# Branch A's attention with the exponentials stationary: v and a ones column moving, f32 transposes behind, and a new order of each step

**Trace summary.** One profiled execution on the slowest core, in us unless ns is written; L12 is line 12 of the kernel. 1 busy time (PEld: TensorE's weight loads), 2 busy tenths in 40 slices (PEclk: granted clock), 3 DMA queues, 4 the chain that ended last, 5 costly groups with the idle time before them and its releaser, 6 DMA issues.

```text
span 572.5 us, 10598 instructions; the slowest of 8 cores (564.9 to 572.5 us)
## 1 busy us (share of the span) xinstructions
PE 479.7 (84%) x3014; PEld 192.7 (34%) x3014; DVE 378.9 (66%) x718; ACT 416.9 (73%) x736; POOL 165.2 (29%) x118
## 2 busy tenths in 40 slices
PE   0145599789899999898999898999988988799994
PEld 0042165344233333333333333333333322334441
DVE  0446367873047777878777887786888737649876
ACT  1302555244599999999999999999999869964443
POOL 1520997455003123112312211311321223420000
PEclk9999689899899999999999999999999979999998
DMA  7999887435501211211331212131117484998983
GB/s 116 204 150 232 193 200 182 135 108 84 97 0 29 57 29 29 57 28 29 66 38 27 54 32 29 29 54 31 29 29 129 59 108 56 237 170 236 281 300 147
DMA packets 77867, 58.69 MB, mean 103 GB/s; under 512 B 55138, under 2 KB 69234, under 8 KB 77044
## 3 DMA queue, kind: packets, MB, share of 16 engines
q1 hardware_dynamic: 67060, 36.42, 26.8%
q0 software_dynamic: 10752, 21.60, 21.3%
HBM read 48.12 MB, written 10.50 MB: 102 GB/s over the span
## 4 chain that ended last, share of the span: by engine, by line
PE 44%; DMA 17%; ACT 12%; issue 12%; DVE 7%; POOL 6%; SPq 1%; ACTq 0%; DVEq 0%; POOLq 0%
PE psum L690 10%; PE psum L744 10%; ACT big L848 8%; PE psum L642 7%; PE psum L656 6%; PE psum L658 5%; DMA big<-x 4%; DMA scr<-row 4%; DMA big<-big 4%; DMA big<-w_ada 4%; ACT big L862 3%; PE psum L624 2%; PE psum L718 2%; DVE big L1080 2%; POOL big L466 1%
## 5 line engine op out<-in xcount | busy, mean ns | idle before, releaser
L848 ACT ACTIVATE big<-psum 128x1024 bf16<-128x1024 f32 x256 | 248.2, 1027 | 16.8 <-PE psum L643 14.2
L490 POOL TENSOR_TENSOR big<-big 128x1536 bf16<-128x1536 f32 (+1 forms) x32 | 84.7, 2648 | 241.3 <-DVE big L1094 241.3
L1080 DVE CUSTOM_DVE_ANT_0 big<-psum,big 128x384 f32<-128x384 f32 (+1 forms) x128 | 75.2, 587 | 50.7 <-PE psum L718 49.2
L656 PE MATMUL psum<-big 128*64 128x512 bf16 x256 | 100.4, 392 | 5.0 <-DVE big L1026 2.6
L642 PE MATMUL psum<-big 64*128 64x512 bf16 x256 | 84.9, 383 | 21.4 <-ACT big L848 20.5
L657 PE MATMUL psum<-big 128*64 128x512 bf16 x256 | 100.8, 394 | 0.0
L659 PE MATMUL psum<-big 128*64 128x512 bf16 x256 | 97.8, 382 | 0.0
L658 PE MATMUL psum<-big 128*64 128x512 bf16 x256 | 97.8, 382 | 0.0
L690 PE MATMUL psum<-big 128*128 128x512 bf16 x352 | 92.1, 384 | 0.0
L643 PE MATMUL psum<-big 64*128 64x512 bf16 x256 | 86.0, 387 | 0.0
L862 ACT ACTIVATE big<-big 128x384 f32<-128x384 f32 (+1 forms) x128 | 78.3, 612 | 6.4 <-DVE big L1080 5.9
(11 more groups left out here) (117 smaller groups left out, 674.3 us busy)
## 6 DMA issues: line engine op xcount, KB each, us to landing
big<-x SPq DMA_DIRECT2D x24, 512.0 KB, 7.1
out<-big SPq DMA_DIRECT2D x15, 512.0 KB, 3.2
big<-w_ada POOLq DMA_DIRECT2D x6, 1024.0 KB, 11.5
big<-x POOLq DMA_DIRECT2D x8, 512.0 KB, 9.5
big<-w_col POOLq DMA_DIRECT2D x13, 256.0 KB, 9.4
big<-big SPq DMA_DIRECT2D x80, 32.0 KB, 3.6
scr<-row POOLq DMA_DIRECT2D x1, 2048.0 KB, 24.9
big<-w_out POOLq DMA_DIRECT2D x8, 256.0 KB, 7.0
```

Of the source, the lines that this page charges most:

```text
L490: e.tensor_tensor(out=P4[hb][:, :, jsl], in0=s4[hb][:, :, jsl], in1=den[:, i0:i0 + 4].unsqueeze(2).broadcast_to([128, 4, 128 * (c1 - c0)]) ...
L656: e.matmul(bank(OB1, lo), V[:, kb, 0:64], pt[:, 0, :], start=st, stop=sp_)
L848: e.activation(out=PT[i % 4], in_=psum[:, sL:sL + 2, :], func=AF.Exp, scale=0.125).then_inc(s_exp, 1)
L1080: e.tensor_tensor_reduce(out=s4[hb][:, h % 4, jsl], in0=bank(7)[:, 0:128 * (c1 - c0)], in1=BT[:, h, jsl], scale=-0.125, scalar=nsink[:, h: ...
```

**Old kernel.**

| what | value |
|---|---|
| time, median of 3 runs (range) | 573.49 us (573.38 to 575.0) |
| the profiled execution's own time, and its span on the slowest core | 574.08 us, 572.5 us |
| TensorE busy | 479.7 us (84%), 3014 matmuls |
| VectorE busy | 378.9 us (66%) |
| ScalarE busy | 416.9 us (73%) |
| GpSimd busy | 165.2 us (29%) |
| L848, the exponentials of branch A | 256, mean 1027 ns |
| L1032, the reciprocals of branch A's denominators | 64, mean 945 ns |

**Reference program.**

```python
def global_attention(q, k, v):             # S = 2048, H = 8, Hkv = 2, D = 64
...
    def one_block(qblk):
        s = jnp.einsum('bqkgd,bskd->bkgqs', qblk, k,
                       preferred_element_type=jnp.float32) * scale
        p = jax.nn.softmax(s, axis=-1)
        return jnp.einsum('bkgqs,bskd->bqkgd', p.astype(v.dtype), v)
...
def reference(x, c, w_ada, ...):
...
    oa = global_attention(qa, ka, va) * jax.nn.silu(ga)
...
    ob = window_attention(qb, kb, vb, rel_table, sink_b[l]) * jax.nn.silu(gb)
    y = jnp.concatenate([oa, ob], axis=-1) @ w_out[l]
    x = x + gate[:, None, :] * rms_norm(y, g_post[l])
```

**Modification.** In branch A's second product the roles of the operands are swapped: each 128x128 block of the exponentials is stationary, and 64 columns of v with a 65th column of ones move. So queries lie on the partitions, and the denominator is one more column of the same product. Each head of the pair has a bank of its own. VectorE takes the reciprocal of 8 columns, multiplies straight out of PSUM into an f32 tile, TensorE transposes this tile in four f32 transposes, and VectorE multiplies the result by the gate. In a step, the second score pair of the next step moves behind the first iteration's products; in the first and the last step of a group the further work goes ahead of the products. Residual x tiles are loaded later: two after the 15th window block and four after the last one. Further lines of the diff adapt sizes, semaphores and the names of waits; the v eviction writes into the new layout.

```diff
-        V = bf16v(o_V, 2048).rearrange("p (b d) -> p b d", b=16)
+
+        V66 = bf16v(o_V, 2112).rearrange("p (s d) -> p s d", s=64)
...
-        Os = f32v(o_A + 2048, 512)
-        Rs = f32v(o_A + 2560, 512)
+        On = f32v(o_A + 2048, 512)
+        ident_f = f32v(o_A + 2560, 128)
...
-        OB1, OB2 = 4, 5
+        OB = (4, 5)
...
                 place(m0 + 6, ("gb", 2, 0))
             else:
+                work[m0 + 6].append(("atr", G - 1, 0, 0))
                 work[m0 + 7].append(("bpv", G - 1, 0, 0))
...
-                if n == 13:
-                    e.wait_ge(s_f, number[("ga", 3, 1)] + 1)
-                    for tb in range(4):
+                if n == 14:
+                    e.wait_ge(s_f, number[("ga", 3, 0)] + 1)
+                    for tb in range(2):
                         sp_xr(e, tb)
-                if n == 14:
-                    e.wait_ge(s_f, number[("ga", 3, 2)] + 1)
-                    for tb in range(4, NXR):
-                        sp_xr(e, tb)
+            e.wait_ge(s_f, number[("ga", 3, 2)] + 1)
+            for tb in range(2, NXR):
+                sp_xr(e, tb)
...
             for m in range(nM):
+                seam = m % 8 in (7, 0)
                 if m + 1 < nM:
                     pe_a_qk(e, 2 * m + 2)
+                pe_b_qk(e, m // 8, m % 8)
+                if seam:
+                    pe_work(e, m)
+                else:
+                    pe_a_pv(e, 2 * m)
+                if m + 1 < nM:
                     pe_a_qk(e, 2 * m + 3)
-                pe_b_qk(e, m // 8, m % 8)
-                pe_a_pv(e, 2 * m)
+                if seam:
+                    pe_a_pv(e, 2 * m)
                 pe_a_pv(e, 2 * m + 1)
-                for k, a, b, part in work[m]:
-                    if k == "bpv":
-                        pe_b_pv(e, a)
-                    elif k == "g1":
-                        pe_gate(e, a)
-                    elif k == "g2":
-                        pe_gate_bcast(e, a)
-                    else:
-                        pe_feat(e, k, a, b, part)
+                if not seam:
+                    pe_work(e, m)
             for ch in range(8):
                 e.wait_ge(d_wo[ch], 16)
             for tb in range(NT):
                 pe_out(e, tb)
+                if tb == 1:
+                    pe_a_tr(e, 15)
                 if tb == 3:
                     pe_b_pv(e, NT - 1)
...
-            st, sp_ = (kb == 0), (kb == NT - 1)
             if i == 0:
                 e.wait_ge(s_rt, n_rt(12))
                 e.wait_ge(s_vev, 8)
-            if kb == 0 and g >= 1:
-                e.wait_ge(s_apc, 2 * g)
             e.wait_ge(s_exp, i + 1)
-            e.matmul(bank(OB1, lo), V[:, kb, 0:64], pt[:, 0, :], start=st, stop=sp_)
-            e.matmul(bank(OB1, hi), V[:, kb, 64:128], pt[:, 1, :], start=st, stop=sp_)
-            e.matmul(bank(OB2, lo), ones_bf, pt[:, 0, :], start=st, stop=sp_)
-            e.matmul(bank(OB2, hi), ones_bf, pt[:, 1, :], start=st, stop=sp_).then_inc(s_pv, 1)
+            for u in range(2):
+                if kb == 0 and g >= 1:
+                    e.wait_ge(s_apc, 2 * g - 1 + u)
+                for t in range(4):
+                    mm = e.matmul(bank(OB[u])[:, 66 * t:66 * t + 65], pt[:, u, 128 * t:128 * t + 128], V66[:, 4 * kb + u, 0:65],
+                                  start=(kb == 0 and t == 0), stop=(kb == NT - 1 and t == 3))
+            mm.then_inc(s_pv, 1)
+
+        def pe_a_tr(e, g):
+            pe_wait_bank6(e, ("atr", g, 0))
+            if g == 0:
+                e.wait_ge(s_init, 7)
+            e.wait_ge(s_apc, 2 * g + 2)
+            for t in range(4):
+                mm = e.transpose(bank(6)[:, 128 * t:128 * t + 128], On[:, 128 * t:128 * t + 128], ident_f)
+            mm.then_inc(s_atr, 1)
...
-            e.memset(ones_bf, 1.0).then_inc(s_init, 1)
-            e.memset(ones_f, 1.0).then_inc(s_init, 1)
+            e.memset(V66.rearrange("p (b u) d -> p b u d", u=4)[:, :, 0:2, 64:65], 1.0).then_inc(s_init, 1)
...
+            e.memset(ones_f, 1.0).then_inc(s_init, 1)
+            e.wait_ge(d_cbf, 16)
+            e.tensor_copy(out=ident_f, in_=ident_bf).then_inc(s_init, 1)
...
-                if m < nM and k8 == 7:
-                    dve_a_copy(e, G)
                 for k, a, b, part in (work[m] if m < nM else ()):
                     if k == "bpv":
                         dve_b_out(e, a)
+                    elif k == "atr":
+                        dve_a_post(e, a)
                     elif k == "g1":
                         dve_gate_row(e, a)
                     elif k == "g2":
                         dve_gate_copy(e, a)
                     elif part == 1:
                         dve_feat(e, k, a, b)
-                if 1 <= G < 16 and k8 < 4:
-                    dve_a_recip(e, G - 1, k8)
-                if 1 <= G < 16 and k8 == 4:
-                    dve_a_post(e, G - 1)
+                if m < nM and k8 == 7:
+                    dve_a_norm(e, G)
...
-                if tb < 4:
-                    dve_a_recip(e, 15, tb)
+                if tb == 1:
+                    dve_a_post(e, 15)
                 if tb == 3:
                     dve_b_out(e, NT - 1)
-                if tb == 4:
-                    dve_a_post(e, 15)
...
-        def dve_a_copy(e, g):
+        def dve_a_norm(e, g):
+            ops = psum[:, OB[0]:OB[1] + 1, 0:264].rearrange("p u (t d) -> p u t d", t=4)
+            o4 = On.rearrange("p (t u d) -> p t u d", t=4, u=2)
             e.wait_ge(s_pv, NT * (g + 1))
+            e.reciprocal(out=rc.rearrange("p (u t) -> p u t", u=2), in_=ops[:, :, :, 64]).then_inc(s_ar, 1)
+            e.wait_ge(s_ar, g + 1)
             if g >= 1:
-                e.wait_ge(s_ap, 6 * g)
-            e.tensor_copy(out=Rs, in_=bank(OB2)).then_inc(s_apc, 1)
-            e.tensor_copy(out=Os, in_=bank(OB1)).then_inc(s_apc, 1)
-
-        def dve_a_recip(e, g, k):
-            qsl = slice(128 * k, 128 * k + 128)
-            if k == 0:
-                e.wait_ge(s_apc, 2 * g + 2)
-            e.reciprocal(out=Rs[:, qsl], in_=Rs[:, qsl]).then_inc(s_ap, 1)
+                e.wait_ge(s_atr, g)
+            for u in range(2):
+                e.tensor_tensor(out=o4[:, :, u, :], in0=ops[:, u, :, 0:64], in1=rc[:, 4 * u:4 * u + 4].unsqueeze(2).broadcast_to([128, 4, 64]),
+                                op=ALU.mult).then_inc(s_apc, 1)
         def dve_a_post(e, g):
             hp, qc = g // 4, g % 4
             qsl = slice(qc * 512, (qc + 1) * 512)
-            e.wait_ge(s_ap, 6 * g + 4)
+            e.wait_ge(s_atr, g + 1)
             e.wait_ge(s_gt, gate_number[("ga", hp, qc)] + 1)
-            e.tensor_tensor(out=Rs, in0=Rs, in1=GT[:, hp, qsl], op=ALU.mult).then_inc(s_ap, 1)
-            e.wait_ge(s_ap, 6 * g + 5)
-            e.tensor_tensor(out=GT[:, hp, qsl], in0=Os, in1=Rs, op=ALU.mult).then_inc(s_ap, 1)
+            e.tensor_tensor(out=GT[:, hp, qsl], in0=bank(6), in1=GT[:, hp, qsl], op=ALU.mult).then_inc(s_ap, 1)
```

More of the change, by code:

```diff
@@ L114, in build_program @@
         o_X = region(1024)
-        o_V = region(2048)
+        o_V = region(2112)
         o_BT = region(3072)
@@ L118, in build_program @@
         o_B = region(7680)
-        o_SM = region(1168)
+        o_SM = region(1024)
         assert off[0] <= TOTAL_WORDS
@@ L156, in build_program @@
         ident_bf, sel_q, sel_k = cbf[:, 0:128], cbf[:, 128:256], cbf[:, 256:384]
-        ones_bf = bf16v(small(32), 32)
         c_sb = f32v(small(8), 8)
@@ L176, in build_program @@
         es = f32v(small(128), 128)
-        ones_f = f32v(small(128), 128)
-        assert sm[0] <= o_SM + 1168
+        ones_f = ropec[:, 0:128]
+        rc = f32v(small(8), 8)
+        assert sm[0] <= o_SM + 1024
         wab = [bf16v(o_G + i * 2048, 2048).rearrange("p (k n) -> p k n", k=8) for i in range(4)]
@@ L249, in build_program @@
         s_v, s_vev, s_pf, s_pfe = sem("s_v"), sem("s_vev"), sem("s_pf"), sem("s_pfe")
-        s_qk, s_exp, s_pv, s_apc, s_ap = sem("s_qk"), sem("s_exp"), sem("s_pv"), sem("s_apc"), sem("s_ap")
+        s_qk, s_exp, s_pv, s_ar, s_apc, s_atr, s_ap = sem("s_qk"), sem("s_exp"), sem("s_pv"), sem("s_ar"), sem("s_apc"), sem("s_atr"), sem("s_ap")
         s_f, s_fev, s_tanh, s_gt = sem("s_f"), sem("s_fev"), sem("s_tanh"), sem("s_gt")
@@ L317, in build_program @@
         gate_number = {job: k for k, job in enumerate(gates)}
-        in_bank6 = [w[0:3] for ws in work for w in ws if w[3] == 0] + [("bpv", NT - 1, 0)]
+        in_bank6 = [w[0:3] for ws in work for w in ws if w[3] == 0] + [("atr", 15, 0), ("bpv", NT - 1, 0)]
         order6 = {job: k for k, job in enumerate(in_bank6)}
@@ L553, in pe_program, with pe_work @@
                 pe_out(e, tb)
+                if tb == 1:
+                    pe_a_tr(e, 15)
                 if tb == 3:
                     pe_b_pv(e, NT - 1)
+        def pe_work(e, m):
+            for k, a, b, part in work[m]:
+                if k == "bpv":
+                    pe_b_pv(e, a)
```

(18 more changed lines are left out.)

**Effect.** Faster: a run takes 3.2% less time than it did.

| what | before | after |
|---|---|---|
| median time | 573.43 us | 554.74 us (553.68 to 555.87, 4 runs) |
| ratio to before, 95% interval | | 0.9675 (0.9641 to 0.9709) |
| span of the profiled execution, slowest core | 572.5 us | 554.3 us |
| TensorE, VectorE, ScalarE busy | 479.7, 378.9, 416.9 us | 453.1, 299.7, 410.5 us |
| from the first to the last exponential of the window scores | 152.6 to 507.7: 355.1 us | 152.6 to 488.4: 335.8 us |

The kernel is 18.7 us faster. The attention stage starts at the same time and is 19.3 us shorter; nothing was won elsewhere.

What follows compares the result with a forecast made beforehand. The prediction took ScalarE to bound the attention stage, with only its idle time to win: 10 of 12.8 us won, about 1 us lost in the output stage, 573.5 - 9 = 564.5 us, range 556 to 572 us.

Steps and rivals of the forecast that it cites:

- the first: Branch A's attention, about 150 to 508 us: ScalarE, busy 39.06 of 40 us, is the limit; only its idle time can be won.
- listed waits: ScalarE, 150 to 515 us: 13.5 us for score products, 5.9 for VectorE's window scores; some 12.8 of 19.4 us can be won.
- The order of the step: Attention steps: scores for the next step no longer stand ahead of both products; no size of its own was given.
- The price of the new products: TensorE, each step: sixteen loads with 65 columns moving cost 0.5 to 0.9 us, no more than the 0.86 us before.
- The rival of 605 us: Each of sixteen products pays its full 0.10 us load; TensorE limits some 88 steps, about 0.4 us more each; slower: 0.12.
- The f32 transposes: TensorE, each group: about 1 us, falling into a step without a feature product.
- The output stage: After the attention stage: about 1 us lost to the last transposes, with the later x loads hidden.
- The gate projection: Its stretch has waits of 2.40 and 3.04 us before an exponential and about 1.2 us more, hardly touched by the change.

**Why the predicted gain came out too small.**

The direction was right. The time of 564.5 us was 9.8 us too high, and the measured 554.7 us lies 1.3 us below the range that was given. The step that failed is the first: ScalarE, busy 39.06 of 40 us, was taken as the limit of the attention stage, so that only its listed waits could be won, 19.4 us, and of these 12.8. The runs showed TensorE as the limit in most of the stage's steps, with time to win inside rows that show ScalarE busy: leaving products out of TensorE alone won 12.9 us.

- **The main cause.** In steps with a feature product, six of a group's eight, the limit before was TensorE. It issued scores, products and feature products for 2.65 us without a wait, while ScalarE can repeat a step every 2.40 to 2.41 us where it has no tanh of the gate. Branch A's products took four pairs 0.22 us apart, 0.86 us a step; the change makes them sixteen short ones of 0.03 us each, 0.50 us a step (with the swap and the old order of the step). With that TensorE's step falls below ScalarE's. Six such steps together took 15.82 to 15.85 us before in five groups, with or without a tanh of 0.52 us on ScalarE, and 14.54 us after, or 15.05 to 15.06 us with the tanh. Leaving out nearly all ones products (those that sum the denominators) in the kernel before, which relieves TensorE and touches nothing on VectorE, took 12.9 us (ratio 0.9776, 0.9757 to 0.9795). Part of this came as waits after all: in groups 4, 5, 8 and 9 ScalarE waited 0.82 to 1.05 us for scores at the start, 0.14 to 0.16 us without the ones products, and still 0.82 to 0.93 us with short reciprocals.
- **The second part** is VectorE's reciprocals. Cutting them to 8 of 128 columns took 2.3 us in the 88 steps of groups 1 to 11 (241.4 to 239.1; 16 groups, counted from 0), and 5.6 us over the kernel (ratio 0.9902, 0.9878 to 0.9926). On top of the ones products left out it took about as much again, some 2.2 us in these steps. But alone it won nothing in groups 2, 3, 6, 7 and 10, whose first six steps stayed at TensorE's 15.82 to 15.86 us. Both reliefs together reach 0.9685 (0.9627 to 0.9743), the swapped products with the old order 0.9678 (0.9643 to 0.9713), the whole change 0.9675 (0.9641 to 0.9709). So the swap explains the gain within the intervals. That it does so by relief of TensorE first and of VectorE second follows from the equal sizes and the traces; no run gave the swap one relief without the other.
- **The order of the step** was booked as part of the gain. It is worth 1.3 us in the 88 steps, and in groups 12 and 13 the changed kernel is slower than with the old order. There TensorE waits 2.2 to 5.1 us by core for the window blocks' transposing transfers, against 0.7 to 2.8 us with the old order, where the products that need them stand last in the step. On the slowest core the granted clock then fell to 1.2 GHz, for 6.8 us during and after a wait of 1.85 us, and for 3.4 us after one of 3.21 us. Over the two groups it was 0.89 to 0.96 on seven of eight cores, and with the old order 1.00 on six of eight. That the waits and the clock are the cause was read, not tried apart. With the old products the new order on TensorE, without VectorE's part of it, cost about 33 us (ratio 1.0567).
- **The price of the new products** was bounded at 0.5 to 0.9 us a step, and "no more than before" was right. But the 0.36 us that it saves (0.86 to 0.50) was given no worth, since TensorE was held to be no limit. The rival of 605 us, each product paying a full load time, did not come: loads of about 0.10 us each overlap, sixteen of them in 0.50 us. Its price was also too low: 0.75 us more of products was to make a step only 0.4 us longer, and TensorE had no such slack in these steps.
- **The f32 transposes** were put at 1 us per group and hidden; four take 0.63 us in the trace. The output stage lost 0.5 us (55.5 to 56.0), where 1 us was forecast.
- **The gate projection** was taken as hardly touched. The first group behind it, group 14, did gain (22.7 to 24.8 us by core before, 20.0 to 21.5 us after), and groups 12 and 13 differ by several us from core to core.

**What to carry to other kernels.**

A busy share near 100% does not name the limit when two engines hand work to each other each step: look in the timeline for the engine that waits for nothing from step to step, and compare the period with the shortest period that the other engine shows anywhere in the stage for the same work. An engine's listed waits are no ceiling for a gain, since gaps and instructions recorded back to back can hide slack in every step. Relieving one engine shows its worth only as far as the next limit: here 0.24 us in a plain step, down to ScalarE's pace. A delay in another queue need not count while such a limit holds: in groups 2, 3, 6, 7 and 10 VectorE's reciprocals moved the exponentials of single steps, but not the sum of six.

**What the runs showed of the hardware.**

- Recorded ScalarE durations do not measure work alone. The same exponential of 1024 columns had a mean of 1027 ns before and 1208 ns after, with no idle time before most of them, in a stage 19.3 us shorter. With the old order of the step, at the same best pace of 2.41 us, the mean was 1065 ns. The Trainium skill, "ScalarE: Activation LUTs", section "What ACT_TABLE_LOAD costs", says that back-to-back activations overlap; the trace before agrees (two take 1.94 us together, of 1.03 us each).
- A change between kinds of product on TensorE cost about 0.1 us here: with the new order in the kernel before, two more per step made 2.65 us into 2.88 us. The Trainium skill, "TensorEngine Tiling (Array Packing)", section "Key Properties", says that changing the tiling mode drains the engine. The trace agrees as far as it goes: 0.31 us from a product to one of another kind against 0.22 us within a kind.
- A VectorE operation with two inputs in SBUF can stall beside GpSimd. In the kernel before, six of the 32 gate products took 2.99 to 3.00 us, each beside a window normalisation on GpSimd for 2.45 us of it; the 24 that met none took 0.62 to 0.69 us. They held up VectorE's next work at the group's end:

```profile
258.20 2.75 POOL L490 TENSOR_TENSOR big<-big 128x1536 bf16<-128x1536 f32 x1 [7.49 <-DVE big L1094]
```

```profile
258.50 2.99 DVE L1057 SCALAR_TENSOR_TENSOR big<-big 128x512 bf16<-128x512 f32 x1
261.42 0.60 DVE L1080 CUSTOM_DVE_ANT_0 big<-psum,big 128x384 f32<-128x384 f32 x1
```

After the change its longest was 1.40 us, where it met only the last 0.84 us of a normalisation. The Trainium skill, "GPSIMD Engine Reference", section "8. Key points", names this contention for VectorE instructions with two SBUF inputs. No run here isolates its share of the gain.
